# First stage of a hybrid decoder block: weight units split once and stored split, work ordered by pairs of tiles

## The edit

Each of the 16 units (12 of input, 4 of output weights) is now loaded raw and split once, in the first pair of tiles, and its two parts are stored side by side in device memory (`split_d`, 2 MB a unit). From the second pair on, SyncE loads both parts straight into the ring of four, and nothing is split. The rounds go by pairs of tiles: each unit is used for both tiles while it lies in the ring, the output units too, so that a pair takes 16 units. Recurrence, output projection and routing are laid into new places on all engines; the routing of a tile comes a pair later than its output projection, and what is left of the last pairs stands behind the loop. The gate state product moved from a buffer of the projections to that of the attention, the small projection to another bank, and residual and sum have a buffer for each tile of the pair. `rawu` shares its place with `mhi` and `mlo`.

```diff
-            rawu = pa("rawu", [2, 2048])
-            uhi = pa("uhi", [4, 2048], F32R)
-            ulo = pa("ulo", [4, 2048], F32R)
+            u2 = pa("u2", [4, 2, 2048], F32R)
+            with ExitStack() as splitting:
+                rawu = splitting.enter_context(nc.sbuf_tensor("rawu", [P, 2, 2048], F32))
+            mhi = pa("mhi", [2, D], F32R)
+            mlo = pa("mlo", [2, D], F32R)
...
+        split_d = nc.dram_tensor("split_d", [16, P, 2, 2048], F32, kind="Internal").ap()
...
         def rounds(eng, body):
-            for at in range(4):
-                body(at, at // 2, at % 2, at)
-            with eng.Fori(2, 6) as s:
-                body(s * 2, s, 0, 4)
-                body(s * 2 + 1, s, 1, 5)
-            for at in range(12, ROUNDS):
-                body(at, at // 2, at % 2, at)
+            for at in range(3):
+                body(at, at)
+            with eng.Fori(3, PAIRS - 2) as s:
+                body(s, 3)
+            for at in range(PAIRS - 2, PAIRS):
+                body(at, at)
...
+            def raw_unit(n):
+                if n >= 2:
+                    sp.wait_ge(v_ul, n - 1)
...
+                sp.dma_start(dst, w[:, k:k + (KD if m == "x" else 4), cols_]).then_inc(d_ru[n % 2], 16)
+            def store_unit(n):
+                sp.wait_ge(v_ul, n + 1)
+                sp.dma_start(split_d[n], u2[:, n % 4, :, :].bitcast(F32)).then_inc(d_st[n % 4], 16)
+            def unit(s, n, at):
+                if n >= 4:
+                    released(sp, s, n - 4, at)
+                elif at == 1:
+                    stored(sp, n + 12)
+                else:
+                    released(sp, s - 1, n + 12, at - 1)
+                if at == 1:
+                    stored(sp, n)
+                sp.dma_start(u2[:, n % 4, :, :].bitcast(F32), split_d[n]).then_inc(d_un[n % 4], 16)
...
+            def unit_hi(n):
+                act.wait_ge(d_ru[n % 2], n // 2 * 16 + 16)
+                if n >= 4:
+                    released(act, 0, n - 4, 0)
+                    stored(act, n - 4)
+                act.activation(u2[:, n % 4, 0, :], rawu[:, n % 2, :], ACT.Copy).then_inc(a_uh, 1)
...
+            def first_half(s, n, at, of, free, count):
+                ready(s, n, at)
+                for t in range(2):
+                    after(pe, free[t], count)
+                    m = rows_of_unit(n, t, *of(t))
+                m.then_inc(pe_un, 1)
+            def second_half(s, n, at, of, steps):
+                ready(s, n, at)
+                for t in range(2):
+                    done(rows_of_unit(n, t, *of(t)), steps[t])
...
+            def body(s, at):                               # TensorE
+                rec, post, tx, more = parts(at)
+                q, p = s - 2, s - 1
+                a, b = s * 2, s * 2 - 1
...
+                gla_out(a, 0, s)
+                if rec:
+                    after(pe, "dve_ml.ml", b)
+                    first_half(s, 12, at, of_m, ("act_in.za", "act_in.zb"), s)
+                    second_half(s, 13, at, of_m, ("pe_op.a0", "pe_op.b0"))
+                    first_half(s, 14, at, of_m, ("dve_x2.a0", "dve_x2.b0"), p)
+                if post:
+                    after(pe, "dve_ssd.cbm", a)
+                    ranks(q * 2 + 1)
+                ssd_out(a, 0)
+                if rec:
+                    second_half(s, 15, at, of_m, ("pe_op.a1", "pe_op.b1"))
```

More of the change, by code:

```diff
@@ L95 @@
     "act_cv": ["silu"],
[L97 to L101, removed]
-    "dve_mix": ["gla", "ssd"],
[L104 to L109, removed]
+    "pe_rec": ["seg", "cum", "tqk", "scores", "out"],
+    "pe_gst": ["gst"],
+    "pe_ssd": ["tact", "cb", "intra", "inter"],
+    "pe_st": ["state"],
+    "act_rec": ["e16", "elt", "eb", "e1", "e2", "e3"],
+    "act_qk": ["qkT"],
+    "act_tok": ["tok"],
+    "act_sqg": ["sqg"],
+    "act_sqs": ["sqs"],
+    "dve_rec": ["ramp", "q", "k", "ks", "sp"],
+    "dve_g": ["dg", "sg"],
+    "dve_sc": ["sc"],
+    "dve_ssd": ["xdt", "yd", "cbm", "m"],
+    "dve_xw": ["xw"],
+    "dve_y": ["y0", "y1", "y2", "y"],
+    "dve_s": ["ds", "ss"],
+    "p_rg": ["eps", "rstd"],
+    "p_rs": ["eps", "rstd"],
+    "dve_mix": ["gla", "ssd"],
+    "pe_tm": ["tm"],
+    "dve_mt": ["mT"],
+    "act_mh": ["mh"],
+    "dve_ml": ["ml"],
+    "pe_op": ["a0", "b0", "a1", "b1"],
+    "dve_x2": ["a0", "b0", "a1", "b1"],
+    "pe_oz": ["a0", "a1", "b0", "b1"],
+    "dve_xz": ["a0", "a1", "b0", "b1"],
+    "act_sq": ["sq"],
+    "p_out": ["eps", "rstd"],
+    "act_h2": ["h2"],
+    "pe_th": ["th2"],
+    "dve_th": ["h2T"],
+    "pe_lg": ["lg"],
+    "dve_rt": ["lg", "tok", "top", "neg", "idx", "idxf", "hot", "mask"],
     "act_rt": ["exp"],
+    "dve_gate": ["rs", "gate"],
+    "pe_rk": ["rank"],
+    "dve_pos": ["pos", "hp", "slotf", "sloti", "cnt", "tokn"],
 }
@@ L469, in load @@
                 sp.dma_start(raw[:, q % RING, :, :], v_[:, bass.ds(e * KD, KD), c:c + UC]).then_inc(d_raw[q % RING], 16)
[L471 to L503, removed]
@@ L505, in _ @@
-            rounds(sp, body)
+            raw_unit(0)
+            raw_unit(1)
+            x_in(1)
+            x_in(2)
+            def body(s, at):
+                rec, post, tx, more = parts(at)
+                q, p = s - 2, s - 1
+                if at == 0:
+                    for n in range(2):
+                        store_unit(n)
+                        raw_unit(n + 2)
+                    x_in(3)
+                    for n in range(2, 8):
+                        store_unit(n)
+                        raw_unit(n + 2)
+                    x_in(4)
+                    for n in range(8, 16):
+                        store_unit(n)
+                        if n + 2 < 16:
+                            raw_unit(n + 2)
+                    for n in range(3):
+                        unit(1, n, 1)
+                    return
+                unit(s, 3, at)
+                if post:
+                    after(sp, "dve_x2.a1", q)
+                    sum_out(q, 0)
+                    after(sp, "dve_x2.b1", q)
+                    sum_out(q, 1)
+                unit(s, 4, at)
+                if tx:
+                    x_in(s * 2 + 3)
+                if post:
+                    h2_out(q, 0)
+                    h2_out(q, 1)
+                unit(s, 5, at)
+                residual(p, 0, not post)
+                for n in range(6, 10):
+                    unit(s, n, at)
+                residual(p, 1, not post)
+                unit(s, 10, at)
+                if more:
+                    x_in(s * 2 + 4)
+                for n in range(11, 16):
+                    unit(s, n, at)
+                if at + 1 < PAIRS:
+                    for n in range(3):
+                        unit(s + 1, n, at + 1)
+                else:
+                    for n in range(12, 15):
+                        last_unit(n)
@@ new lines, in slots @@
+            def slots(j, n):
+                after(pool, "dve_gate.gate", j)
+                after(pool, "dve_pos.sloti", j)
+                own_wait(n)
+                for k in range(TOPK):
+                    pool.indirect_dma_start(
+                        out=tab_d, out_offset=bass.IndirectOffsetOnAxis(ap=sloti[:, k:k + 1].bitcast(U32), axis=0),
+                        in_=pair[:, k, :].bitcast(I32), in_offset=None).then_inc(d_slots, 16)
+            for j in range(3):
+                norm_root(j, j)
@@ new lines, in body @@
+            def body(s, at):
+                rec, post, tx, more = parts(at)
+                q = s - 2
+                n = (3, 7, 13)[at] if at < 3 else s * 10 - (9 if at == PAIRS - 1 else 8)
+                if post:
+                    out_root(q * 2, 0, n)
+                    out_root(q * 2 + 1, 1, n + 1)
+                if at >= 3:
+                    slots(q * 2 - 1, n + 2)
+                n = n + (3 if at >= 3 else 2 if post else 0)
+                if tx:
+                    norm_root(s * 2 + 3, n)
+                    n = n + 1
+                if rec:
+                    gla_root(s * 2 - 1, n)
+                    ssd_root(s * 2 - 1, n + 1)
+                    n = n + 2
+                if post:
+                    slots(q * 2, n)
+                    n = n + 1
+                if more:
+                    norm_root(s * 2 + 4, n)
+                    n = n + 1
+                gla_root(s * 2, n)
+                ssd_root(s * 2, n + 1)
@@ new lines, in qk_out @@
+            def qk_out(r):
+                after(act, "pe_rec.tqk", r)
+                after(act, "pe_rec.out", r - 1)
+                q4 = qT[:, :, :].rearrange("p (b h) i -> p b h i", h=2)
+                for h in range(2):
+                    p_ = slice(h * DK, (h + 1) * DK)
+                    act.activation(q4[p_, :, h, :], tp[p_, 0:2 * P].rearrange("p (b i) -> p b i", b=2), ACT.Copy)
+                copy(kT[:, :, :], tp[:, 2 * P:4 * P].rearrange("p (b i) -> p b i", b=2), "act_qk.qkT")
@@ new lines, in tok_out, with gla_squares @@
+            def tok_out(r):
```

(359 more changed lines are left out.)

1275 lines of the change are left out of this document (608 added, 667 removed).

## What the kernel has to compute

```python
for l in range(DEPTH):                      # DEPTH = 1, x: (1, 2048, 1024) float32
    h = rmsnorm(x, norm_mix_w[l])
    proj = h @ w_in[l]                      # 1024 -> 3096 columns
    q, k, v, g, a_low, z, xbc, dt_raw = jnp.split(proj, split_pts, axis=-1)
    ...                                     # gated linear attention -> gla_out (512)
    ...                                     # convolution, Mamba-2 SSD scan -> ssd_out (512)
    mixed = jnp.concatenate([gla_out, ssd_out], axis=-1).astype(x.dtype)
    x = x + mixed @ w_out[l]
    h2 = rmsnorm(x, norm_ffn_w[l])
    x = x + moe_ffn(h2, router_w[l], ...)   # top 4 of 32 experts
return rmsnorm(x, final_norm_w)
```

## The kernel as it stood

| what | value |
|---|---|
| time, median of 3 runs | 3812.86 us (3812.01 to 3816.05) |
| the profiled execution's own time, span | 3800.19 us, 3798.6 us |
| PE busy | 3485.6 us (92%) |
| DVE busy | 2470.0 us (65%) |
| ACT busy | 1941.0 us (51%) |
| DMA | 704.12 MB, mean 185 GB/s |
| weight units split in the first stage (DVE) | 160, 364.9 us |

### One profiled run, no edit

How to read it: one execution, slowest core, us unless ns; L and a number is a source line. 1 busy time by engine, 2 the same in 40 slices (tenths; PEclk the granted TensorE clock), 3 DMA queues, 4 the chain that set the end, 5 groups by cost and what they waited for, 6 DMA issues and landing times.

```text
span 3798.6 us, 60038 instructions
## 1 busy us (share of the span) xinstructions
PE 3485.6 (92%) x22305; PEld 3205.4 (84%) x22305; DVE 2470.0 (65%) x2914; ACT 1941.0 (51%) x2319; POOL 637.5 (17%) x848
## 2 busy tenths in 40 slices
PE   5888888989888669999999999999999999999993
PEld 5777777777777559999999999998888899999993
DVE  3766767757667455566556666667667677777774
ACT  3545555545554234444444444455555565656664
POOL 1011111111111221111111212122122121221211
PEclk9999999999999779999999999999999999999996
DMA  4544455444554265556656666566666676777776
GB/s 149 170 154 156 145 176 170 165 151 157 164 168 155 72 190 172 171 161 187 188 170 186 201 185 207 178 196 205 217 206 208 204 232 220 216 223 220 239 235 244
DMA packets 546294, 704.12 MB, mean 185 GB/s; under 512 B 19296, under 2 KB 449520, under 8 KB 546176
## 3 DMA queue, kind: packets, MB, share of 16 engines
q1 hardware_dynamic: 521744, 626.35, 49.8%
q0 software_dynamic: 24432, 76.27, 8.6%
HBM read 636.96 MB, written 65.60 MB: 185 GB/s over the span
## 4 chain that ended last, share of the span: by engine, by line
PE 79%; DVE 7%; DMA 5%; ACT 4%; issue 4%; POOL 0%; DVEq 0%; ACTq 0%; POOLq 0%; SPq 0%
PE acc L1719 20%; PE acc L1721 10%; PE acc L1715 10%; PE acc L1716 9%; PE acc L1717 9%; PE pp L1478 8%; PE pp L1467 3%; DVE ulo L1065 3%; DMA rawu<-in_w_out 2%; PE tpm L1698 2%; DMA rawu<-in_w_in 2%; PE tpm L1692 2%; PE tp L1451 1%; ACT uhi L760 1%; PE pp L1490 1%
## 5 line engine op out<-in xcount | busy, mean ns | idle before, releaser
L1356 DVE TENSOR_TENSOR wlo<-raw,whi 128x2048 fp32r<-128x2048 f32 x388 | 887.8, 2288 | 304.5 <-ACT whi L951 304.5
L1719 PE MATMUL acc<-xhl,whi 128*128 128x512 f32 (+3 forms) x2304 | 764.3, 384 | 2.4 <-ACT ybuf L966 2.4
L951 ACT ACTIVATE whi<-raw 128x2048 fp32r<-128x2048 f32 x388 | 741.4, 1911 | 20.0 <-DMA raw<-in_moe_w_gate 17.9
L590 POOL TENSOR_TENSOR gate_op<-gate_op 1x1 f32<-1x1 f32 x359 | 168.0, 468 | 3009.1 <-ACT ybuf L966 876.4
L1721 PE MATMUL acc<-xhl,wlo 128*128 128x256 f32 (+3 forms) x2304 | 624.0, 271 | 0.0
L1715 PE MATMUL acc<-xhl,whi 128*128 128x272 f32 (+3 forms) x1792 | 535.6, 299 | 9.1 <-DVEq L1411 9.1
L1716 PE MATMUL acc<-xhl,whi 128*128 128x272 f32 (+3 forms) x1792 | 530.8, 296 | 0.0
L1717 PE MATMUL acc<-xhl,wlo 128*128 128x272 f32 (+3 forms) x1792 | 530.6, 296 | 0.0
L1719 PEld LDWEIGHTS acc<-xhl,whi 128*128 128x128 f32 x2304 | 431.5, 187 | 65.8 <-issue 2.6
L1065 DVE TENSOR_TENSOR ulo<-rawu,uhi 128x2048 fp32r<-128x2048 f32 x160 | 364.9, 2287 | 146.7 <-ACT uhi L760 145.8
L1721 PEld LDWEIGHTS acc<-xhl,wlo 128*128 128x128 f32 x2304 | 437.4, 190 | 0.0
(11 more groups left out here) (290 smaller groups left out, 6786.5 us busy)
## 6 DMA issues: line engine op xcount, KB each, us to landing
raw<-in_moe_w_gate SPq DMA_DIRECT2D x130, 1024.0 KB, 4.8
raw<-in_moe_w_up SPq DMA_DIRECT2D x130, 1024.0 KB, 4.7
raw<-in_moe_w_down SPq DMA_DIRECT2D x128, 1024.0 KB, 7.0
rawu<-in_w_in SPq DMA_DIRECT2D x96, 1024.0 KB, 5.7
rawu<-in_w_out SPq DMA_DIRECT2D x64, 1024.0 KB, 5.0
xin<-in_x SPq DMA_DIRECT2D x16, 512.0 KB, 3.3
xres<-in_x SPq DMA_DIRECT2D x16, 512.0 KB, 4.8
xacc_d<-xres SPq DMA_DIRECT2D x16, 512.0 KB, 6.8
```

The costliest lines, as they stand in the source:

```text
L590: pool.tensor_tensor(gate_op[0:1, 0:1], gate_op[0:1, 1:2], gate_op[0:1, 1:2], ALU.add).then_inc(gate_ran, 1)
L951: act.activation(whi[:, q % RING, :, :], raw[:, q % RING, :, :], ACT.Copy).then_inc(a_hi, 1)
L1356: dve.tensor_tensor(wlo[:, q % RING, :, :], raw[:, q % RING, :, :], whi[:, q % RING, :, :].bitcast(F32), ALU.subtract).then_inc(v_lo, 1)
L1719: pe.matmul(into[:, 0:2 * n].rearrange("p (c n) -> p c n", c=2), hi_, of[:, k, :, 0:n], start=(k == 0), stop=False)
```

## Expected

TensorE, with gaps, was taken to set the first stage's time. Seven pairs -112 us, first pair +60 and tail +10 summed to -42 us, 3771 us; predicted 3770 us, range 3705 to 3830, chances 0.70 faster, 0.08 same, 0.22 slower.

## Timing with the edit

New time over old: 0.9661, so faster.

The kernel after takes 3679.55 us (median of 4 runs, 3675.12 to 3687.58) against 3812.44 us before (median of 4): ratio 0.9661, 95% interval 0.9647 to 0.9675. That is 133 us faster; 42 us were forecast.

The account below looks back on a forecast made before the run.

Parts of the forecast that it names:

- Gaps of TensorE: First stage: TensorE's idle gaps expected to shrink from about 18 to 2 or 3 us a pair.
- VectorE's lighter queue: First stage: 160 splitting units become 16, so VectorE loses up to 20 x 2.29 = 46 us a pair.
- a chain of load, split and wait: First stage: this sequence leaves the chain; 4.97 us of DMA stands for it in the profile.
- A full pair from 154 to 138 us: First stage, each pair of tiles: 154 to 138 us as gaps shrink, TensorE working 136 us a pair before.
- Tail +10 us: End of the first stage: routing comes a pair later, so the tail carries two more tiles of it, +10 us.
- First pair +60 us: First pair of tiles: reads 16 MB, stores 32 MB and splits the output units too; +60 us with slack.
- The traffic term: First pair: reading 16 MB and storing 32 MB takes at least 144 us at some 333 GB/s.
- an estimate of 95 us for TensorE: First pair: its twelve units need about 95 us of TensorE, the start from which its growth was reckoned.
- slack: First pair: unsized allowance included in the +60 us.
- Transfers of 2 MB too slow: Unit loads at 240 GB/s or less: 36 MB take 150 us a pair, first pair 200; 3900 us; slower overall 0.22.
- The strongest way to a slower time: Slow 2 MB transfers: seven pairs win 28 us against 115 lost at first pair and tail; slower overall 0.22.
- -112 (seven pairs): First stage: seven pairs, each going from 154 to 138 us, together save 112 us.

## Review

### Why the prediction was wrong, and what was right in it

The direction was right, and in the main the mechanism; the size was not: 42 us were forecast and 133 us measured, and 3679.55 us lies outside the range of 3705 to 3830 us. Of the 77 us that the profiled executions show beyond the forecast, the last pair with its tail makes 39, the first pair 18, the second pair 14 and the five full pairs between (the third to the seventh) 6. The other 14 us are the distance of the two profiled executions from their medians.

**Main cause.** The repeated splits on VectorE and ScalarE made most of the gaps of TensorE. It is shown from both sides. With the new order and the paired output projection kept, but each unit split again in every pair, a full pair took 155.3 us; without the splits it takes 138.6 us. With the old order, its loads and its waits kept, but the split operations made narrow (64 of 2048 columns), a full pair fell from 155.8 to 140.0 us. The four numbers leave 0.5 to 1.5 us a pair to the new order; what the order gave, it gave outside the full pairs. Of the whole gain, the new order with its pairing is 42 us (medians 3807.82 to 3766.13 us, with splits in every pair), or 31 us in the four stretches of the profiled executions below. The rest, 87 to 91 us (the kernel before took 3812.44 us in one measurement and 3807.82 in the other), is the stored split, what it cost in the first pair already taken off. With narrow splits, which leave most of the splitting out, the old order took 1203.5 us for the four stretches, about the 1209.0 us of the whole change.

| stretch, us | old order, split | new order, split | old order, narrow splits | new order, split stored |
|---|---|---|---|---|
| first pair | 100.6 | 104.2 | 100.6 | 142.2 |
| second pair | 157.9 | 148.2 | 135.7 | 128.2 |
| five full pairs | 778.8 | 776.3 | 700.2 | 692.8 |
| last pair to the first expert product | 290.9 | 268.8 | 267.0 | 245.8 |
| sum | 1328.2 | 1297.5 | 1203.5 | 1209.0 |

**Gaps of TensorE, forecast 18 down to 2 or 3 us a pair.** Right in kind. Idle time fell from 94.8 / 5 = 19.0 to 31.9 / 5 = 6.4 us a pair. The forecast put it down to VectorE's lighter queue, up to 46 us a pair (measured 223 / 5 = 44.6), and to a chain of load, split and wait. ScalarE's copies it did not count; they freed 39 us of ScalarE a pair. Only 19.5 us of TensorE's waits in the five pairs named the split, but making the splits narrow took 78.6 us away, because other steps stood behind splits in the fixed order of each engine. Narrowing VectorE's subtraction alone took 42 us, ScalarE's copy alone 22 us.

**A full pair from 154 to 138 us.** Nearly exact, 155.8 to 138.6 us, but partly by luck, as two errors cancelled: some 4 us more idle time stayed (6.4 us), and TensorE's busy time, taken as fixed at 136 us, fell from 684.03 / 5 = 136.8 to 660.93 / 5 = 132.2 us for the same products, while the granted clock rose from 0.95 to 0.97.

**Tail +10 us.** This is the step that failed most, in two ways. First, the routing that comes a pair later was added to the tail and not taken off where it left: the second pair fell by 29.7 us and not by 16. In the new order with splits kept in every pair, which has this shift too, it was 9.7 us shorter than before. Second, the last pair and its tail were taken as one ordinary pair (-16 us) and a serial rest (+10 us). The stretch from the start of the last pair to the first expert product fell by 45.1 us instead, with one more pair's routing in it: 39 us of the miss. Two causes share the fall about evenly: the new order took 22.1 us of this stretch with splits in both kernels, and taking the splits away took 23.9 us in the old order and 23.0 us in the new. The time behind the last input product did grow, by 5.1 us (101.6 to 106.7), but output products of four tiles lie there now and of two before, so this does not measure the +10 alone. By which steps the new order shortened the stretch stays open.

**First pair +60 us.** Sized too high by 18 us: it grew by 41.6 us, from 100.6 to 142.2. The traffic term was right: 48 MB, forecast to take at least 144 us, moved in 142.2 us at 341 GB/s. The start of it, an estimate of 95 us for TensorE, was 6 us below the 100.6 us that the first pair took, and no slack came on top. With the stores and the four output units taken out of the first pair, and the splits kept in every pair, it took 104.2 us, so some 38 us are theirs. The Trainium skill, "DMA: Bandwidth & Descriptors", section Specifications, gives some 358 GB/s as the limit of one core on device memory, counted as half of what a memory stack gives its two cores; the 341 GB/s of this stretch lie just under it. One core ran here, and no run shows whether that limit held.

**Transfers of 2 MB too slow.** The strongest way to a slower time, 240 GB/s or less, did not happen: the five full pairs moved 272 GB/s at a share of 0.76, and TensorE waited for a stored unit once in the whole stage, for 3.8 us.

So the sum was -112 (seven pairs) + 60 (first pair) + 10 (tail) = -42 us. Measured, the second pair, the five full pairs and the last stretch gave -29.7 - 86.0 - 45.1 = -161 us in place of -102, the first pair +41.6 in place of +60; a start 4 us earlier and 4 us more in the expert stage bring it to -119 us in the profiled executions. The four misses, in the second pair, the five full pairs, the last stretch and the first pair, all lay on the same side.

### What to carry to other kernels

When engines run in order, the cost of an operation that sits in a queue is not what the waits name for it. Narrow it to almost nothing in the old kernel and look at the period: here 20 us of waits named the split over five pairs, and narrowing it took 79 us away. A busy share of 69% on VectorE and 53% on ScalarE in these pairs did not mean that their work was free for TensorE. Work that depends on the weights alone can be done once and read back at twice the bytes, if the transfers still fit beside TensorE's work: here 272 GB/s did, for one slow first pair.

### What the runs showed of the hardware that was not expected

A short wait of TensorE can cost more than its length. In the kernel before, behind a wait for `mixed`, the normed output that ScalarE writes (3.47 us idle before the second line), the products start some 0.21 us apart and later 0.12 us. A wait of 2.65 us, in the first line, stands shortly before it (timeline; start, length, what):

```profile
649.17 0.38 PE L1467 MATMUL pp<-hhi,uhi 128*128 128x256 f32 x1 [2.65 <-DVE ulo L1065]
...
658.65 1.97 PE L1451 MATMUL tp<-ident,mixed 128*128 128x128 f32 x8 [3.47 <-ACT mixed L834]
...
661.06 0.41 PE L1467 MATMUL pp<-hhi,uhi 128*128 128x256 f32 x1
661.27 0.41 PE L1467 MATMUL pp<-hlo,uhi 128*128 128x256 f32 x1
...
662.60 0.28 PE L1467 MATMUL pp<-hlo,uhi 128*128 128x256 f32 x1
662.72 0.28 PE L1467 MATMUL pp<-hhi,ulo 128*128 128x256 f32 x1
```

The granted clock, in the windows view, was 1.00 behind the wait of 2.65 us, 0.50 behind that of 3.47 us and 1.00 again later, so 2.4, 1.2 and 2.4 GHz:

```profile
650.00:655.00 5.00, 5.00 (x44) 4.97 (x42) 2.42 (x2) 4.97 (x10) 0.00 (x0) 1.00 0.84 247
658.60:661.70 3.10, 3.05 (x15) 3.06 (x16) 2.23 (x2) 2.40 (x2) 0.00 (x0) 0.50 0.39 98
662.00:666.00 4.00, 4.00 (x36) 4.00 (x35) 2.24 (x3) 0.00 (x0) 0.00 (x0) 1.00 0.96 324
```

The Trainium skill, "TensorE: Matmul & The Clock Gate", section Part 1: The HAM clock gate, states that the array runs at one of these two levels, the lower one after idleness; behind the wait of 3.47 us the trace agrees. Not each wait lowers the clock, as the one of 2.65 us shows. What the lower level cost here is, as an estimate, half of the 3.05 us that TensorE was busy in the middle stretch, some 1.5 us. Over the five full pairs (the third to the seventh) TensorE was busy 23 us less for the same products (684.03 and 660.93 us), with less idle time between them (94.8 and 31.9 us) and a granted clock of 0.97 in place of 0.95.
